# Two mixtures of experts in paired rounds: the up products one round further ahead of the downs, and the three-chunk expert moved to the last position

### What is the reference?

```python
def grouped_moe(x, router_w, router_b, w_gate, w_up, w_down):
    ...
    combine = jnp.einsum('tk,tke->te', gate,
                         jax.nn.one_hot(idx, N_EXPERTS_2, dtype=jnp.float32)).astype(x.dtype)
    out = jnp.zeros_like(xt)
    for e in range(N_EXPERTS_2):
        h = jax.nn.silu(xt @ w_gate[e]) * (xt @ w_up[e])
        out = out + combine[:, e:e + 1] * (h @ w_down[e])
    return out.reshape(bsz, seq, d)
```

### What does the change do?

In `paired_rounds` TensorE computes `up(r)` in iteration r instead of `up(r - 1)`, while the downs of round r - 2 stay in iteration r; the transposes of round r - 1 are done behind the whole of `up(r)` instead of between its halves. ScalarE, VectorE and the gathers follow this order, and the two scatters of an iteration stand behind each group of downs. The position with three chunks moves from 13 to 15, the last, and the units and token quarters are regrouped to fit. `rows_lead` is moved by one round; with the new order it gives 20 where it gave 22.

```diff
--- before.py
+++ after.py
@@ -282,9 +282,9 @@
 GATHERS1 = [[0], [1, 5], [2, 6, 7], [3, 4]]
 MOE1 = QuadMoe("1", NSTEP, [3, 3, 3, 3, 3, 2, 2, 1], 1, [[0], [1], [2], [3], [4], [5, 6], [7]], [[0, 1, 2, 3, 4], [5, 6, 7]],
                [0, 0, 1, 0, 1, 0, 0, 1, 0, 2, 0, 1, 0, 0, 1, 0, 0, 1, 0, 0, 1, 1])
-SIZES2 = [2, 2, 1, 1, 2, 2, 1, 1, 2, 2, 1, 1, 2, 3, 2, 1]
-UNITS2 = [[0, 1], [2, 3, 4], [5, 6, 7], [8, 9], [10, 11, 12], [13], [14, 15]]
-QUARTERS2 = [range(0, 5), range(5, 10), range(10, 14), range(14, 16)]
+SIZES2 = [2, 2, 1, 1, 2, 2, 1, 1, 2, 2, 1, 1, 2, 2, 1, 3]
+UNITS2 = [[0, 1], [2, 3, 4], [5, 6, 7], [8, 9], [10, 11, 12], [13, 14], [15]]
+QUARTERS2 = [range(0, 5), range(5, 10), range(10, 15), range(15, 16)]
 MOEA = Moe("A", NSTEP2, SIZES2, 2, UNITS2)
 MOEB = Moe("B", NSTEP2, SIZES2, 2, UNITS2)
 MOES = (MOE1, MOEA, MOEB)
@@ -915,7 +915,7 @@
 
             def rows_lead(m):
 
-                return [i for i in range(RING, m.blocks) if m.done_in(i - RING) + 1 > m.last_in(RING)[0]][0]
+                return [i for i in range(RING, m.blocks) if m.done_in(i - RING) + 2 > m.last_in(RING)[0]][0]
 
             pool.wait_ge(sem("x_updated"), 5)
             lead = rows_lead(MOEA)
@@ -1349,8 +1349,6 @@
                                 mm = pe.matmul(banks[r % 2][32 * g:32 * g + 32, :].rearrange("p (w n) -> p w n", w=2),
                                                tokens_of(m.order[i][0], c, k), w, start=k == 0, stop=k == KC - 1)
                         mm.then_inc(sem(f"moe_{passed}"), 1)
-                        if r and not half:
-                            turn_hidden(r - 1)
 
                 def up_quarter(q, s, r):
 
@@ -1442,11 +1440,11 @@
                     turned = scattered = 0
                     left = None
                     for r in range(m.rounds + 2):
+                        if r < m.rounds:
+                            up(r)
                         if 1 <= r <= m.rounds:
-                            up(r - 1)
-                        if r == m.rounds + 1:
-                            turn_hidden(m.rounds - 1)
-                        if 1 <= r <= 10:
+                            turn_hidden(r - 1)
+                        if r < 10:
                             if left:
                                 upto(*left)
                             gather_quarter(gathered, banks[3])
@@ -1456,11 +1454,9 @@
                             for p in range(4):
                                 scatter_pair(turned - 1, p, banks[p], left if p == 3 else ("hidden_turned", m.rounds))
                             scattered += 4
-                        ended = m.downs(r - 2)
-                        for n in range(max(2, len(ended))):
-                            if n < len(ended):
-                                down(ended[n])
-                            if n < 2 and 4 <= r <= m.rounds:
+                        for together in m.downs(r - 2):
+                            down(together)
+                            if r >= 4 and r <= m.rounds:
                                 scatter_pair(scattered // 4, scattered % 4, banks[3], left)
                                 scattered += 1
                                 left = ("added", scattered)
@@ -2109,12 +2105,12 @@
                     for n in range(4):
                         gathered_quarter(n)
                     for r in range(m.rounds + 3):
-                        if 2 <= r <= m.rounds + 1:
-                            take_round(r - 2)
+                        if r < m.rounds:
+                            silu_round(r)
                         if 1 <= r <= m.rounds:
-                            silu_round(r - 1)
-                        if 1 <= r <= 10:
-                            gathered_quarter(3 + r)
+                            take_round(r - 1)
+                        if r < 10:
+                            gathered_quarter(4 + r)
                         if r >= 3 and r % 2 and r <= m.rounds:
                             take_results(r // 2 - 1)
                             take_places(r // 2 - 1)
@@ -2989,8 +2985,8 @@
 
                 def paired_rounds():
                     for r in range(m.rounds + 2):
-                        if 1 <= r <= m.rounds:
-                            multiply(r - 1)
+                        if r < m.rounds:
+                            multiply(r)
                         if 4 <= r <= m.rounds:
                             for p in range(2):
                                 add(r // 2 - 2, 2 * (r % 2) + p, banks[3])
@@ -3001,8 +2997,8 @@
                             place_slots(r // 2 - 1)
                         if r == m.rounds:
                             place_slots(final)
-                        if r in (4, 8):
-                            one_hots(m, 1 + r // 4)
+                        if r in (3, 7):
+                            one_hots(m, 2 + r // 4)
 
                 if m is MOE1:
                     quad_segments()
```

### What did one profiled run look like?

One profiled execution on the slowest core, in us unless ns is written; L12 is line 12 of the kernel. 1 busy time (PEld: TensorE's weight loads), 2 busy tenths in 40 slices (PEclk: granted clock), 3 DMA queues, 4 the chain that ended last, 5 costly groups with the idle time before them and its releaser, 6 DMA issues. The chain is left out here.

```text
span 2338.5 us, 29578 instructions
## 1 busy us (share of the span) xinstructions
PE 2098.2 (90%) x12194; PEld 954.0 (41%) x12194; DVE 499.3 (21%) x1278; ACT 379.3 (16%) x878; POOL 116.4 (5%) x275
## 2 busy tenths in 40 slices
PE   5999998999999899999999999687798879879886
PEld 2574543444676343222222222154432328443232
DVE  2043841000159220000000011012311122131113
ACT  2022431000341321000000010022110010121011
POOL 2000000000000000000000000000000000000000
PEclk9999999999999999999999999887899899889999
DMA  9231359342673579999999999940899982079993
GB/s 319 93 123 45 136 182 329 134 146 90 238 266 132 219 280 362 412 407 398 408 402 412 404 406 411 373 151 0 326 422 422 422 314 73 36 317 422 422 418 148
DMA packets 192023, 644.22 MB, mean 275 GB/s; under 512 B 11635, under 2 KB 44875, under 8 KB 156043
## 3 DMA queue, kind: packets, MB, share of 16 engines
q1 hardware_dynamic: 165440, 469.92, 52.7%
q0 software_dynamic: 25824, 172.09, 18.1%
q10 hardware_dynamic: 619, 0.23, 0.0%
HBM read 641.15 MB, written 1.05 MB: 275 GB/s over the span
## 5 line engine op out<-in xcount | busy, mean ns | idle before, releaser
L1366 PE MATMUL bank<-ring,wide 128*32 128x512 f32 x3520 | 412.2, 598 | 22.2 <-DMA ring<-in_l_moe_w 20.6
L1403 PE MATMUL bank<-dreg,RB 128*32 128x512 f32 x2592 | 312.2, 601 | 7.4 <-DMA dreg<-in_l_moe_w 4.6
L1366 PEld LDWEIGHTS bank<-ring,wide 128*32 128x32 f32 x3520 | 108.6, 110 | 276.3 <-issue 245.1
L1349 PE MATMUL bank<-ring,wide 128*32 128x512 f32 x1472 | 189.0, 631 | 28.7 <-DMA ring<-in_w_up 27.3
L974 PE MATMUL bank<-wide,ring 128*128 128x256 f32 x832 | 182.1, 381 | 0.6 <-ACT wide L1808 0.6
L2945 DVE TENSOR_TENSOR H<-SG,bank 128x256 f32<-128x256 f32 x82 | 34.7, 423 | 689.6 <-ACT SG L2057 689.6
L974 PEld LDWEIGHTS bank<-wide,ring 128*128 128x128 f32 x832 | 158.5, 191 | 24.1 <-issue 2.2
L964 PE MATMUL bank<-ring,wide 128*128 128x512 f32 x352 | 158.2, 609 | 1.1 <-DMA ring<-in_w_kv 0.9
L1403 PEld LDWEIGHTS bank<-dreg,RB 128*32 128x32 f32 x2592 | 79.5, 110 | 190.7 <-issue 180.5
L1273 PE MATMUL bank<-ring,wide 128*128 128x512 f32 x352 | 154.6, 592 | 0.9 <-ACT wide L1808 0.9
L2972 DVE TENSOR_TENSOR TOK<-bank,TOK 128x512 f32<-128x512 f32 x84 | 57.9, 692 | 307.7 <-PE bank L1425 164.4
(11 more groups left out here) (445 smaller groups left out, 1617.7 us busy)
## 6 DMA issues: line engine op xcount, KB each, us to landing
ring<-in_l_moe_w SPq DMA_DIRECT2D x120, 1024.0 KB, 16.1
dreg<-in_l_moe_w POOLq DMA_DIRECT2D x88, 1024.0 KB, 8.5
dreg<-in_w_down POOLq DMA_DIRECT2D x64, 1024.0 KB, 12.8
ring<-in_w_gate SPq DMA_DIRECT2D x56, 1024.0 KB, 14.9
ring<-in_w_up SPq DMA_DIRECT2D x56, 1024.0 KB, 18.8
ring<-in_l_mod_w SPq DMA_DIRECT2D x24, 2048.0 KB, 8.2
ring<-in_l_moe_w SPq DMA_DIRECT2D x40, 768.0 KB, 12.7
ring<-in_l_ffn_w SPq DMA_DIRECT2D x22, 1024.0 KB, 10.0
```

The costliest lines, as they stand in the source:

```text
L1349: mm = pe.matmul(banks[r % 2][32 * g:32 * g + 32, :].rearrange("p (w n) -> p w n", w=2), tokens_of(m.order[i][0], c, k), w, start=k == 0, ...
L1366: mm = pe.matmul(banks[r % 3][32 * g:32 * g + 32, :].rearrange("p (w n) -> p w n", w=2), tokens_of(m.order[i][0], c, k), quads[:, s, :, k ...
L1403: mm = pe.matmul(banks[4 + 2 * m.lane(m.unit(m.order[i][0])) + h][32 * g:32 * g + 32, :], HQ[:, r % 4, j, 32 * q:32 * q + 32], dring[:, i ...
```

### What were the times without the change?

| what | value |
|---|---|
| median of 3 runs | 2340.3 us (2338.3 to 2343.08) |
| profiled execution, its own time | 2340.3 us |
| its span in the profile | 2338.5 us |
| PE busy | 2098.2 us (90%) |
| DVE busy | 499.3 us (21%) |
| ACT busy | 379.3 us (16%) |
| HBM read | 641.15 MB, 275 GB/s over the span |
| mixture A / B on TensorE | from about 1679 to 1920 us / from about 2084 to 2325 us of the span |

### Did it help?

Change in run time: +0.81%.

The changed kernel takes 2359.6 us in the median (2354.9 to 2361.9) beside 2339.3 us before on the same measure; the ratio over all runs is 1.0081, with a 95% interval of 1.0067 to 1.0094, about +19 us (the two medians are 20.3 us apart). The profiled execution has a span of 2358.0 us beside 2338.5. PE is busy for slightly less time than before (2087.9 us against 2098.2), and the bytes are the same 641.15 MB. TensorE's time without matmuls grows by 29.8 us, from 240.3 to 270.1. So the 19 us are waiting and not work.

What follows compares the result with a forecast made beforehand. Weight transfers at 421 GB/s bound mixtures A and B; about 19 us more work behind the last landing, against landing 5 to 15 us earlier, nets say 9 us a stage, +18 us for two: 2358 us, range 2342 to 2372.

Steps and rivals of the forecast that it cites:

- The stage is bound by its bytes, so its middle does not change.: In the two later mixtures of experts, A and B: weight transfers at 421 GB/s keep the middle's length, whatever the work order.
- the 239 us worked out for all bytes of a stage: Each mixture's 16 experts of 6 MiB, 100.7 MB, take about 239 us at 421 GB/s.
- What stands behind the last landing grows by 19 us.: End of each mixture: TensorE work after the last up weights land, 26 us before, grows by about 19 us.
- a turn of places: Behind the last landing in each mixture: this or a turn of hidden rows adds about 1 us.
- The last landing comes 5 to 15 us earlier.: In each mixture, 2 to 6 MiB fewer down blocks fetched before the last up half, 5 to 15 us at 421 GB/s.
- The two parts of the change: End of each mixture: three-chunk expert last needs its weights by round 11; downs run one round later behind the ups.
- The way to the other side: Both mixtures: exposed 10.4 us wait for last up half hidden behind round 8's downs, about 2321 us; faster 0.12.
- The sum of the forecast: Both mixtures: about 19 us more behind the landing against 5 to 15 us earlier landing, say 9 each, +18 us.

### Why was the prediction right, and where its sum was off?

The main cause: with the change, 21.5 us more of TensorE's time stands in B (20.4 us in A) behind the moment when the last up weights have landed, while that moment comes only 11.6 us (10.3 us in A) earlier. That makes each mixture about 10 us longer, and the kernel 19 us (ratio 1.0081). Moving the three-chunk expert to the last position alone cost 11.9 us, the new order alone 3.3 us.

**The stage is bound by its bytes, so its middle does not change.** The prediction took this from 421 GB/s over 182 us. It held: the DMA still ran at 419 to 423 GB/s in the last windows before the landing. The proof is the pair of kernels that fetched half of the gate and up bytes in B alone: there the change made B 5.0 us shorter instead of 9.9 us longer, with A at its +10.1 us as before. So the loss belongs to the byte bound, and not to the order of the instructions as such. That the 239 us worked out for all bytes of a stage lie close to B's 240.5 us is chance: 86.19 MB were moved between B's first up product and the last landing (214.5 us), and 26.0 us of work followed.

**What stands behind the last landing grows by 19 us.** The prediction summed one up round (7.2 us), the downs of two rounds and four scatters (11.6 us), about 1 us for a turn of places (the transposes ahead of a unit's scatters) or of hidden rows, less 0.9 us. The trace has 7.0 us for the up round, 5.8 us for each of the two rounds of downs with their scatters, 1.5 us for the turn of places with its wait, 0.9 us for transposes of hidden rows, and last downs that are 0.7 us shorter, together 20.3 us. Both kinds of transposes were there, where the sum had one of them. The larger missing piece is the clock: the first half round after the long wait ran 5.12 us instead of 3.6, at a granted clock of 0.50 (the 1.2 GHz level) at its start. With it the sum is 21.8 us, and 21.5 us were measured.

**The last landing comes 5 to 15 us earlier.** It came 11.6 us earlier in B and 10.3 us in A, so the estimate of about 10 was right, and partly by luck, as its reason was only two thirds of it. Fewer down bytes account for 3.36 MB, 8.0 us. The other 3.6 us fit a hole in the DMA before the change, where the last up half could not start because its slot was in use until the end of round 11 (256 and 288 GB/s in two windows of 5 us). The prediction looked at bytes alone and did not see that the kernel before left the DMA short of work there. No run took away this hole alone, so its 3.6 us are worked out from the rate and not measured.

**The two parts of the change.** The prediction named both and did not weigh them. The position costs most, because it puts a whole up round and a round of downs behind the last landing (40.6 us of work there in B instead of 26.0); the order puts only one round of downs there (33.6 us), and part of that is given back by the earlier landing. In the trace of the new order alone, A became 0.3 us longer and B 6.2 us, of which an estimated 3.8 us are a hole in the DMA in B (168 GB/s in one slice of 5.3 us) that A doesn't have.

**The way to the other side.** It had been that an exposed wait of 10.4 us for the last up half would be hidden behind the downs of round 8. The 10.4 us were read wrongly: they are the time from the issue of that transfer to its landing, and TensorE itself waited only 1.55 us for it, so hardly anything was there to hide. After the change TensorE waits 10.7 us at that point. While it stood still the DMA ran at 419 to 423 GB/s, so the landing was held back by bytes and not by a late start. The sum of the forecast did not use the 10.4 us.

### What carries over to other kernels?

In a stage that is bound by its transfers, cut the time at the landing of the last weights, and count the engine time that stands behind it: it is paid in full, while work in front of it is covered as long as the DMA stays busy. Order the work so that the last load serves a small piece and that little which needs only earlier loads is left for later; here the expert with the most work per byte, put last, cost 11.9 us by itself. Then look for holes in the DMA rate shortly before the end, where a transfer waits for a slot: an earlier refill should gain there, which no run here tried. And where the bytes do not bind, the same order need not lose: B was 5.0 us shorter with half of the up bytes, an estimated 1.8 us of it from the clock.

### What did the runs show of the hardware?

TensorE pays for a wait a second time when it starts again. With the change, the granted clock was 1.00 before a wait of 10.7 us for the last up half of B, 0.50 within it (2290 to 2295 us) and still 0.50 from 2295 to 2300 us, and the half round of ups behind it took 5.12 us in place of 3.57; with the three-chunk expert moved and the old order it was 9.65 us of waiting and 5.98 us. Before the change a wait of 3.3 us in A was already followed by 5.34 us, and one of 1.55 us in B by 3.64 us. The Trainium skill, page "TensorE: Matmul & The Clock Gate", section "What's actually happening", tells that the throttled clock is the default state and that activity releases it, with two levels only; the trace agrees, with 0.50 and 1.00 as the levels on either side of the wait.

The same products between A and B, whose code no kernel changed, took different times. The chain of the kernel before, and that of the kernel with only the positions changed, 64 matmuls at L964:

```profile
2018.67 30.60 PE bank L964 x64
```

```profile
2021.50 27.75 PE bank L964 x64
```

The granted clock from 2020 to 2040 us was 0.89 in the first and 1.00 in the second. That is a difference of 2.9 us in one stretch of one execution, most of it from the clock (0.11 of 20 us is an estimated 2.2 us) and nearly as much as the 3.3 us that the new order alone costs in the whole kernel, so an effect of this size needs the repeated times and can't be read from two profiles.
